# Mixer: value and output-gate weights split into high and low parts, with the freed room coming from keys and values stored away

## What was changed

Of the ring, only two tiles' worth of keys and values stays in use while the mixer runs (`kept_place`). Tiles 0 to 5 are written there in turn and stored to DRAM by SP (`v_all`, `k_all`), and `sp_keys_back` loads them into their places during the last tile; the first scores of the attention wait for that. The rest of the ring takes the high parts of six chunks of `w_v` and four chunks of `w_o`; the low parts overwrite the weights themselves. The high and low parts of `hT` lie in `k.gate`. The value product of tiles 1 to 7 and the gate's chunks 4 to 7 of tiles 3 to 7 are then made in three fp32r passes. ScalarE makes the high parts by a copy, VectorE the low parts by a subtraction.

```diff
+KEPT_TILES = 2
+AWAY = 1024 // 128 - KEPT_TILES
+SPLIT_V, SPLIT_O = 2, 4
+FIRST_SPLIT_V, FIRST_SPLIT_O = 1, 3
...
+    V.w_o_hi = k.rounded(V.kT)[:, :, 0:512]
+    V.w_v_hi = k.rounded(V.val[:, 0:KC - SPLIT_V, :])
+    words = k.gate.rearrange("p a n -> p (a n)")
+    V.h_hi = k.rounded(shaped(words[:, 0:(KC - SPLIT_V) * P], (KC - SPLIT_V, P)))
+    V.h_lo = k.rounded(shaped(words[:, D:D + (KC - SPLIT_V) * P], (KC - SPLIT_V, P)))
...
+    V.w_v_lo, V.w_o_lo = k.rounded(V.w_v[:, SPLIT_V:, :]), k.rounded(V.w_o[:, SPLIT_O:, :])
...
+def kept_place(t):
+    return t if t >= AWAY else AWAY + t % KEPT_TILES
...
@@ sp_mixer
             sp_first_queries(k, l)
+            sp_keys_back(k, l)
...
+        if t < AWAY:
+            E.wait_ge(S_.mix_act.at("kT", l, t))
+            nc.sync.dma_start(d["v_all"][t], V.val[:, kept_place(t), :]).then_inc(*S_.q_out.dma())
+            nc.sync.dma_start(d["k_all"][t].rearrange("p (h n) -> p h n", h=MH), V.kT[:, :, at(kept_place(t))]).then_inc(*S_.q_out.dma())
...
+def sp_keys_back(k, l):
+
+    S_, E, V, d = k.S, k.sp, k.mix, k.d
+    E.wait_ge(S_.q_out.at(l, AWAY - 1), S_.mix_pe.at("v", l, NT - 1), S_.mix_pe.at("go", l, NT - 1))
+    for t in range(AWAY):
+        k.nc.sync.dma_start(V.kT[:, :, at(t)], d["k_all"][t].rearrange("p (h n) -> p h n", h=MH)).then_inc(*S_.w_v_in.dma())
+    k.nc.sync.dma_start(V.val[:, 0:AWAY, :], d["v_all"].rearrange("t p n -> p t n")).then_inc(*S_.w_v_in.dma("keys back", l))
...
@@ pe_go_rest
+    if t < FIRST_SPLIT_O:
+        parts = [(V.hT[:, c, :], V.w_o[:, c, :]) for c in range(GATE_FIRST, KC)]
+    else:
+        E.wait_ge(S_.mix_act.at("w_o", l), S_.mix_dve.at("w_o", l), S_.mix_act.at("h_hi", l, t), S_.mix_dve.at("h_lo", l, t))
...
+def pe_value(k, l, t):
+
+    S_, E, V = k.S, k.pe, k.mix
+    if t < FIRST_SPLIT_V:
+        return [(V.hT[:, c, :], V.w_v[:, c, :]) for c in range(KC)], 6
+    E.wait_ge(S_.mix_act.at("w_v", l), S_.mix_dve.at("w_v", l, 1), S_.mix_act.at("h_hi", l, t), S_.mix_dve.at("h_lo", l, t))
+    value = [(V.hT[:, c, :], V.w_v[:, c, :]) for c in range(SPLIT_V)]
+    for n in range(KC - SPLIT_V):
+        hi, lo = V.h_hi[:, n, :], V.h_lo[:, n, :]
+        value += [(hi, V.w_v_hi[:, n, :]), (lo, V.w_v_hi[:, n, :]), (hi, V.w_v_lo[:, n, :])]
+    return value, SPLIT_V + 10
...
@@ act_mixer
+            if t >= KEPT_TILES and t - KEPT_TILES < AWAY:
+                E.wait_ge(S_.q_out.at(l, t - KEPT_TILES))
...
             act_qk(k, l, t + 1)
+            E.wait_ge(out.at("h1", l, t + 1), dve.at("h0", l, t + 1))
+            s.activation(V.h_hi, V.hT[:, SPLIT_V:, :], ACT.Copy).then_inc(*out.up("h_hi", l, t + 1))
+        if t == FIRST_SPLIT_V - 1:
+            s.activation(V.w_v_hi, V.w_v[:, SPLIT_V:, :], ACT.Copy).then_inc(*out.up("w_v", l))
+        if t == FIRST_SPLIT_O - 2:
+            s.activation(V.w_o_hi, V.w_o[:, SPLIT_O:, :], ACT.Copy).then_inc(*out.up("w_o", l))
...
@@ dve_mixer
+        if t + 1 < NT:
+            E.wait_ge(out.at("h0", l, t + 1), act.at("h_hi", l, t + 1))
+            v.tensor_tensor(V.h_lo, V.hT[:, SPLIT_V:, :], V.h_hi.bitcast(F32), ALU.subtract).then_inc(*out.up("h_lo", l, t + 1))
         for lv in range(2, LEVELS):
             dve_level(k, l, t, lv)
+            if t == FIRST_SPLIT_V - 1 and lv in (4, 5):
+                n = at(lv - 4, (KC - SPLIT_V) // 2)
+                E.wait_ge(act.at("w_v", l), pe.at("v", l, t))
+                v.tensor_tensor(V.w_v_lo[:, n, :], V.w_v[:, SPLIT_V:, :][:, n, :], V.w_v_hi[:, n, :].bitcast(F32), ALU.subtract).then_inc(*out.up("w_v", l, lv - 4))
+        if t == FIRST_SPLIT_O - 1:
+            E.wait_ge(act.at("w_o", l), pe.at("go", l, t))
+            v.tensor_tensor(V.w_o_lo, V.w_o[:, SPLIT_O:, :], V.w_o_hi.bitcast(F32), ALU.subtract).then_inc(*out.up("w_o", l))
...
@@ pe_scores
+        E.wait_ge(S_.w_v_in.at("keys back", l))
```

More of the change, by code:

```diff
@@ L45 @@
 LOGITS = NG + NE
-SCRATCH_2 = {"hn": (1024, 1024), "sums": (1024 + 128, 1024), "hidden": (FFC, 7, P, 512)}
+KEPT_TILES = 2
+AWAY = 1024 // 128 - KEPT_TILES
+SPLIT_V, SPLIT_O = 2, 4
+FIRST_SPLIT_V, FIRST_SPLIT_O = 1, 3
+SCRATCH_2 = {"k_all": (AWAY, 128, 512), "v_all": (AWAY, 128, 512), "hn": (1024, 1024), "sums": (1024 + 128, 1024), "hidden": (FFC, 7, P, 512)}
 NO_TOKEN = 2048.0
@@ L197, in __init__ @@
         self.mod = nc.alloc_sbuf_tensor("mod", [P, DEPTH, 2, 2, KC], F32)
-        self.gate = nc.alloc_sbuf_tensor("gate", [P, 2, D], F32)
+        self.gate = self.memory("gate", 2 * D)[:].rearrange("p (a n) -> p a n", a=2)
         self.small = nc.alloc_sbuf_tensor("small", [P, 1024], F32)
@@ L871, in pe_go_rest @@
 def pe_go_rest(k, l, t):
-    V = k.mix
-    k.mm(k.ps[5], [(V.hT[:, c, :], V.w_o[:, c, :]) for c in range(GATE_FIRST, KC)], start=False).then_inc(*k.S.mix_pe.up("go", l, t))
+    S_, E, V = k.S, k.pe, k.mix
[3 more added lines that the diff above has]
+        E.wait_ge(S_.mix_act.at("w_o", l), S_.mix_dve.at("w_o", l), S_.mix_act.at("h_hi", l, t), S_.mix_dve.at("h_lo", l, t))
+        parts = [(V.hT[:, c, :], V.w_o[:, c, :]) for c in range(GATE_FIRST, SPLIT_O)]
+        for n in range(KC - SPLIT_O):
+            hi, lo = V.h_hi[:, SPLIT_O - SPLIT_V + n, :], V.h_lo[:, SPLIT_O - SPLIT_V + n, :]
+            parts += [(hi, V.w_o_hi[:, n, :]), (lo, V.w_o_hi[:, n, :]), (hi, V.w_o_lo[:, n, :])]
+    k.mm(k.ps[5], parts, start=False).then_inc(*S_.mix_pe.up("go", l, t))
 def pe_level(k, l, t, lv):
@@ L927, in pe_mixer @@
             E.wait_ge(read.at("o_read", l, t - 1))
-        value = [(V.hT[:, c, :], V.w_v[:, c, :]) for c in range(KC)]
-        k.mm(ps[3], value[:6], stop=False)
+        value, first = pe_value(k, l, t)
+        k.mm(ps[3], value[:first], stop=False)
         E.wait_ge(read.at("m_q", l, t))
@@ L933, in pe_mixer @@
         k.turn([(ps[6][:, at(j)], V.m_q[:, at(j)]) for j in range(3)]).then_inc(*out.up("mT", l, t))
-        k.mm(ps[3], value[6:], start=False).then_inc(*out.up("v", l, t))
+        k.mm(ps[3], value[first:], start=False).then_inc(*out.up("v", l, t))
         E.wait_ge(made.at("mT", l, t))
@@ L1117, in act_mixer @@
             kv = k.ps[bank].rearrange("p (h n) -> p h n", h=2)
-            s.activation(V.val[:, t, n * 256:(n + 1) * 256].rearrange("p (h n) -> p h n", n=MV), kv[:, :, NOPE:], ACT.Copy).then_inc(*E.up())
+            if t >= KEPT_TILES and t - KEPT_TILES < AWAY:
+                E.wait_ge(S_.q_out.at(l, t - KEPT_TILES))
+            s.activation(V.val[:, kept_place(t), n * 256:(n + 1) * 256].rearrange("p (h n) -> p h n", n=MV), kv[:, :, NOPE:], ACT.Copy).then_inc(*E.up())
             if t > 0:
@@ L1146, in act_mixer @@
         E.wait_ge(pe.at("turn_k", l, t))
-        s.activation(V.kT[:, :, at(t)], k.ps[7].rearrange("p (h n) -> p h n", h=MH), ACT.Copy, scale=V.kn_g).then_inc(*out.up("kT", l, t))
+        s.activation(V.kT[:, :, at(kept_place(t))], k.ps[7].rearrange("p (h n) -> p h n", h=MH), ACT.Copy, scale=V.kn_g).then_inc(*out.up("kT", l, t))
         E.wait_ge(pe.at("o", l, t))
```

## What the kernel has to compute

```python
proj = h @ w_in
g_q, g_k, g_v, g_o, g_a, m_q, m_kv, m_kpe = split_cols(proj, IN_SIZES)
log_a = jax.nn.log_sigmoid((g_a @ w_gate_up + b_gate)) / GLA_TAU
o = gla_chunked(q, k, v, log_a)                   # v = g_v, 4 heads of 128
o = rms_norm(o, gla_out_norm) * silu(g_o)         # the output gate
kv = (rms_norm(m_kv, kv_a_norm) @ w_kv_up)        # MLA keys and values
mla_out = mla_attention(q_nope, q_pe, k_nope, k_pe, mv)
return concat([gla_out, mla_out]) @ w_out
```

## The kernel as it stood

| | |
|---|---|
| median of three runs | 3491.06 us (3485.2 to 3495.21) |
| profiled execution, own time | 3490.19 us |
| its span, first to last instruction | 3488.9 us |
| TensorE busy, share of span | 3372.8 us, 97% |
| VectorE busy | 1998.8 us, 57% |
| ScalarE busy | 1279.3 us, 37% |
| mean granted TensorE clock | 0.988 |

### Profiler output for the unedited kernel

How to read it: one execution, slowest core, us unless ns; L and a number is a source line. 1 busy time by engine, 2 the same in 40 slices (tenths; PEclk the granted TensorE clock), 3 DMA queues, 4 the chain that set the end, 5 groups by cost and what they waited for, 6 DMA issues and landing times. The chain is left out here.

```text
span 3488.9 us, 42666 instructions
## 1 busy us (share of the span) xinstructions
PE 3372.8 (97%) x16675; PEld 2272.9 (65%) x16675; DVE 1998.8 (57%) x3562; ACT 1279.3 (37%) x2233; POOL 473.7 (14%) x575
## 2 busy tenths in 40 slices
PE   7999899999999999998999999999999997999998
PEld 4666567688888876665676888888775683333333
DVE  3666684877757666666848666576664843000002
ACT  2444333455544344443334555443430621111101
POOL 1222110000000002221100000000110002444443
PEclk9999999999999999999999999999999998999999
DMA  6000372355575560003723444754600317887634
GB/s 235 28 28 22 117 251 93 120 181 172 179 269 194 202 225 28 28 22 111 256 88 106 154 148 169 262 193 169 208 15 1 122 73 287 281 306 247 210 97 121
DMA packets 270292, 525.22 MB, mean 151 GB/s; under 512 B 46256, under 2 KB 117624, under 8 KB 263948
## 3 DMA queue, kind: packets, MB, share of 16 engines
q1 hardware_dynamic: 238716, 398.56, 32.7%
q0 software_dynamic: 29920, 123.28, 10.8%
q10 hardware_dynamic: 1456, 0.66, 0.1%
HBM read 615.18 MB, written 114.82 MB: 209 GB/s over the span
## 5 line engine op out<-in xcount | busy, mean ns | idle before, releaser
L226 PE MATMUL psum<-arena_r,arena_r 128*128 128x512 f32 (+1 forms) x4916 | 1165.3, 389 | 8.4 <-DVE arena L2421 3.3
L226 PEld LDWEIGHTS psum<-arena_r,arena_r 128*128 128x128 f32 x4916 | 920.5, 188 | 199.7 <-issue 12.7
L226 PE MATMUL psum<-arena 128*128 128x128 f32 (+11 forms) x3914 | 796.3, 379 | 12.1 <-DVE arena L1246 3.8
L226 PEld LDWEIGHTS psum<-arena 128*128 128x128 f32 (+1 forms) x3914 | 481.9, 191 | 282.1 <-issue 210.4
L4521 PE MATMUL psum<-arena 128*64 128x512 f32 x1536 | 342.5, 598 | 6.1 <-DMA arena<-in_expert_w_gate,be_i 5.3
L2346 ACT ACTIVATE arena_r<-arena 128x1024 fp32r<-128x1024 f32 x192 | 192.2, 1051 | 325.3 <-PE psum L226 304.4
L269 POOL TENSOR_SCALAR stat<-stat 128x1 f32<-128x1 f32 (+1 forms) x120 | 39.6, 330 | 1973.6 <-ACT arena L1017 671.8
L2561 DVE TENSOR_TENSOR arena_r<-arena,arena_r 128x1024 fp32r<-128x1024 f32 x192 | 225.8, 1221 | 131.7 <-ACT arena_r L2346 131.6
L4653 DVE TENSOR_TENSOR arena<-arena,psum 128x512 f32<-128x512 f32 x24 | 16.5, 687 | 427.4 <-PE psum L4521 427.4
L234 PEld LDWEIGHTS psum<-const,arena 128*128 128x128 f32 (+1 forms) x1439 | 168.5, 153 | 129.8 <-issue 84.4
L4521 PEld LDWEIGHTS psum<-arena 128*64 128x64 f32 x1536 | 109.1, 138 | 215.7 <-issue 212.1
(11 more groups left out here) (469 smaller groups left out, 3975.0 us busy)
## 6 DMA issues: line engine op xcount, KB each, us to landing
tmp_hidden<-arena SPq DMA_DIRECT2D x224, 256.0 KB, 2.0
arena<-tmp_hidden SPq DMA_DIRECT2D x112, 512.0 KB, 4.5
arena<-in_w_mlp_down SPq DMA_DIRECT2D x96, 512.0 KB, 6.2
arena<-in_w_ada SPq DMA_DIRECT2D x36, 1024.0 KB, 7.4
weight_ring<-in_w_mlp_up SPq DMA_DIRECT2D x32, 1024.0 KB, 5.6
tmp_x_res<-arena SPq DMA_DIRECT2D x32, 512.0 KB, 5.8
arena<-tmp_x_res SPq DMA_DIRECT2D x24, 512.0 KB, 8.8
arena<-in_w_in SPq DMA_DIRECT2D x4, 2048.0 KB, 15.0
```

Of the source, the lines that this page charges most:

```text
L226: i = self.nc.tensor.matmul(out, lhs, rhs, start=start and n == 0, stop=stop and n == len(pairs) - 1, skip_group_check=read_between)
```

## Timing with the edit

New time over old: 1.0042, so close to no change.

The changed kernel takes **3506.47 us** (median; 3500.9 to 3511.57) against 3493.4 us for the kernel before on the same chip: ratio 1.0042, interval 1.0033 to 1.005, so 11.5 to 17.5 us slower. The forecast was 3502 us, +11.7. The profiled execution is the longest of the runs: own time 3511.57, span 3510.2 us.

The account below looks back on a forecast made before the run. VectorE's strand was taken to end a tile's first half, TensorE the second. Two layers x (6 x 0.57 + 2.6) = 12.0, less 0.3, gave +11.7 us on 3490.2, so 3502 us; range 3488 to 3512.

Parts of the forecast that it names:

- three passes, 124 chunks: Value and gate products, first half of a tile: 21 us of TensorE time saved, hidden behind VectorE's strand, so 0.
- `h_hi`, `h_lo`: Second half, tiles 0 to 6: ScalarE's copy of 768 columns takes 0.84 us, VectorE's subtraction 0.96 us.
- levels late: Second half: VectorE's levels start near 221.17 and not at 219.92, 1.25 us late, behind copy and subtraction.
- delay of a tile, after 0.73 us of slack: Second half: TensorE's readers of the levels have 0.73 us smallest slack; 1.25 - 0.73 + 0.05 gives 0.57 us a tile.
- delay of tile 0: Tile 0: two `w_v_lo` subtractions after levels 4 and 5 make `o` wait, 2.6 us in place of 0.57.
- `w_v_hi`, `w_o_lo`: ScalarE's copy in tile 0, some 2.8 us, and VectorE's subtraction in tile 2, 2.3 us: both covered, 0.
- keys away and back: Stores during the mixer and seven loads in the last tile, 10 us at 306 GB/s: 0, bound 3 us a layer.
- Rival A: First half: TensorE ends it, so its 21 us count; about 3481, or 3469 with the delay covered; chance 8%.
- C: Keys come late: loads one after another make first scores wait 2 to 5 us a layer; 3506 to 3512; chance 12%.
- B: Second half: the levels' slack covers `h_lo`, so tile 0 alone costs; 3494; chance 20%.
- TensorE comes 0 to 0.3 us ahead: First half, kernel before: TensorE reaches `kv_up` 0 to 0.3 us before VectorE's strand, which ends this half by a hair.
- The last tile's own term: Last tile: TensorE's saving there meets ScalarE's `mT` copies at once; 0.2 us a layer at most, 0.3 less in the sum.

Follow-up runs that it names:

- experiment 2: The changed kernel with all copies, subtractions and transfers kept, but value and gate products in float32 again: 3508.45 us, ratio 1.0041.
- experiment 1: The changed kernel with only keys and values stored away and loaded back, no high or low parts, all products float32: 3493.47 us, ratio 0.9995.
- experiment 8: The changed kernel with `h_lo` made for three of its six chunks, the other three reusing these: 3504.03 us, one run.
- experiment 4: The kernel before, with VectorE adding the gate bias for the next tile ahead of the state update: 3486.84 us, ratio 0.9976.
- experiment 5: The changed kernel with low parts behind the levels and the gate bias ahead of the state update: 3483.75 us, ratio 0.9972.
- 3 low parts behind: The changed kernel with `h_lo` behind level 6 and `w_v_lo` made in tile 1, split value from tile 2: 3491.57 us, ratio 0.9995.
- experiment 6: The changed kernel with low parts behind the levels, early gate bias and a second buffer for the gate's exponential: 3475.97 us, ratio 0.9948.
- 7 two gates, before: The kernel before with early gate bias and a second gate buffer, all products float32, no keys stored away: 3486.12 us, ratio 0.9977.

## Review

### Why the prediction held, and where it was off

**By its own steps.** Where a row stands in both columns, the right one is from the trace after.

| step | predicted | measured |
|---|---|---|
| three passes, 124 chunks | 0 of 21 us | 0 (experiment 2) |
| `h_hi`, `h_lo` | 0.84 and 0.96 us | 0.84 and 0.96 us |
| levels late | 1.25 us | 1.20 us |
| delay of a tile, after 0.73 us of slack | 0.57 us | 0.52 us; 0.47 state to state |
| `w_v_lo`, each | 1.75 us | 1.75 us |
| delay of tile 0 | 2.6 us | 2.5 us |
| `w_v_hi`, `w_o_lo` | 2.8 and 2.3 us, hidden | 2.77 and 2.28 us, hidden |
| keys away and back | 0; back in 10 us | 0 (experiment 1); back in 12.4 and 13.1 us, with some 10 us or more to spare |

The working held because the slack was taken from the reader that has least of it: 1.20 - 0.73 + 0.05 is 0.52. `w_o_lo` is hidden as forecast: it ends at 187.74 in the trace, 1.63 us ahead of the state at 189.37, for which VectorE still waits.

Rival A fell with experiment 2, C with experiment 1. Taking 1.35 us of a tile's busy time off the engine at 97% gave no time (experiment 2). The Trainium skill's rule named beside A (Perfetto Trace Analysis, Identifying the Most-Contended Engine) ranks engines by occupancy and would have the most occupied one optimized first. By that rule the cut should have paid; the measurement decides against it. The same section adds that matmul busy time is no good measure of headroom, and with that the measurement agrees. B, by which the slack covers `h_lo`, fell with the 0.52 us in every tile; experiment 8 shows how near it was: with half the columns 0.12 us is left.

**Where the sizes were off.** TensorE's busy time was to fall by some 20 us; the page shows 7. Six tiles, with 52 of a layer's 62 split chunks, have 6.4 us less (257.84 to 251.47) at full clock, so both layers some 13; outside of them the runs differ in the time at half clock, 86.6 us before and 107.6 us after (stretches of 40 us added up), and records are longer there. A chunk saves 0.16 us and not 0.17, as the price of a float32 product had the end of a record in it; at 0 in the sum it did no harm. The idle time ahead of `kv_up`, forecast at 1 to 2 us, is 1.06.

**My reading of the lead.** "TensorE comes 0 to 0.3 us ahead" was short: by experiment 4 it is 0.45 us. Since the forecast went by who is later and not by how much, it did no harm; for experiments 4 and 5 it did. TensorE's busy time in the earlier trace rows, 42.96 us, was no measure of its work in the tile either, which is 42.70.

**What the mixers don't explain.** The mixers' part of each kernel's trace, against the difference of the medians:

| kernel | mixers' part, us | to before | medians, to before |
|---|---|---|---|
| the change | 571.34 | +10.9 | +13.1 |
| 1 transfers alone | 559.88 | -0.5 | -1.4 |
| 2 float32 products | 571.11 | +10.7 | +13.6 |
| 3 low parts behind | 560.38 | 0.0 | -3.3 |
| 4 bias early, before | 555.20 | -5.2 | -8.1 |
| 5 both | 549.02 | -11.4 | -9.7 |
| 6 both, two gates | 544.40 | -16.0 | -17.4 |
| 7 two gates, before | 555.32 | -5.1 | -7.3 |
| 8 half of `h_lo`, one run | 566.23 | +5.8 | +10.6 |

Of the 13.1 us the tiles hold 10.9 (6 x 0.47 + 2.5 and the like in layer 1). The other 2.2 us are of the size by which the two columns differ in either direction elsewhere (up to 3.3, and 4.8 for the single run of experiment 8), so I put no cause to them. That the median's +13.1 lies so near the forecast's +11.7 is therefore in part luck: the tiles gave 1.1 us less than the 12.0 of the sum, and something outside of them gave the rest. The forecast's start of 3490.2 us, one execution, also lies 3.2 us under the median before that the result was compared with. In the profiled execution, stages outside the tiles are longer: from the last full tile of layer 0 to tile 1 of layer 1 950.8 us (945.9 before), and from layer 1's last full tile to the end 1909.8 (1904.8). But experiment 1 has 1910.9 for the latter without any split, and experiment 6 has 950.3 for the former while being the fastest. The last tile's own term, -0.15 us a layer, can't be seen under that: its `o` matmuls (402.52) ran 3.67 us for twelve at a granted clock of 0.50, the 1.2 GHz level, and 2.02 us in the kernel before at 1.00. Both runs have some 10 us at 0.50 in this tile: from 384.8 before, 26.9 us behind the state, and from 395.7 after, 31.8 us behind it. TensorE had been busy for 2.10 us of the 4 us from 380 to 384 before, and for 0.27 us of the 4 us from 392 to 396 after. Why the half level starts later in one run, and so covers the `o` matmuls, stays open.

### What to carry to other kernels

A 97% busy engine can have its busy time cut by 1.2 us a tile and give back nothing: look at the row where the stage's strands meet, and take its releaser, not the share. A new instruction on an engine that waits costs by its place: lateness less the slack of the reader that has least of it, so compute that slack for every reader behind it, and put the instruction behind the last of them where it can go. When a saving is hidden, shorten the strand that hides it, then the next one (a buffer read by the tile before, here): one such step made 0.7 us a tile of the saving count (experiment 5 against 4), two made 1.25 of some 1.6, and even then a row still named VectorE as the releaser.

### What the runs showed of the hardware that I had not expected

- TensorE's busy time in a stretch is more than what it needs: 42.96 us in a tile of 43.20 before, and 42.70 in the same work when nothing held it (experiments 4 and 7). Flagged idle time (0.24 us in some tiles) understates the lead (0.45 us on average) too.
- VectorE's pair of products, L1281 and L1282 after the change, takes 1.49 and 3.09 us where the pair took 2.34 and 2.01: from the first one's start to the second one's end 4.50 us (205.45 to 209.95) against 4.28 (201.73 to 206.01). A single row moved by over 1 us there without the way from state to `hT` moving by 0.1.
- The time at the 1.2 GHz level differs between executions of nearly equal work: 86.6 us in the profile before, 103.8 to 122.0 in the others, and outside of the mixers' tiles a stage of 1905 us comes out up to 8 us apart (1903.5 to 1911.6).
